# A two-layer hybrid encoder on one core: all attention runs with a lag of two units, and down tiles go between up tiles

## The edit

**Attention.** Both halves have AT two units after A1 and AV three, and AV now stands behind AW. AV writes the second "tb" bank at column 512 under semaphores of its own (`pv`, `o_read`). AT waits for the read of the sums ahead of it only where it is wider than 512 columns. In half 1 the three units in flight get three buffers for map 0 and share one for map 1.

**Feed forward.** From the seventh up tile on, each up tile is followed by two down tiles, so a group's first two come one up tile after the next group's third. A tile of down weights now holds both row blocks for 4 of a group's 8 down tiles. On DVE an up tile's two taps stand ahead of the product.

**Shares** are larger for the first output tile, norm transposes, mix transposes and first projection. **Opening:** SP loads the first weights after two of x's row blocks, ACT loads the constants (both layers in one transfer) after x's four copies, DVE prepares them in event PR, which comes one projection later.

```diff
@@
-LAG = (2, 1)
...
 def attend(l, h):
-    lag = LAG[h]
...
-    for u in range(UNITS + lag + 1):
+    for u in range(UNITS + 3):
         if u < UNITS:
             out.append(("A1", l, h, u))
-        if u > lag:
-            out.append(("AV", l, h, u - lag - 1))
         if 1 <= u <= UNITS:
             out.append(("AW", l, h, u - 1))
+        if u >= 3:
+            out.append(("AV", l, h, u - 3))
         if u < UNITS and h == 1 and unit_of(u)[0] == "b":
             out.append(("A2", l, h, u))
-        if lag <= u < UNITS + lag:
-            out.append(("AT", l, h, u - lag))
+        if 2 <= u < UNITS + 2:
+            out.append(("AT", l, h, u - 2))
...
-    out = [("H", l)] * h + up(0)
-    for g in range(1, GROUPS):
-        out += up(g)
-        if g == GROUPS - 1:
-            out.append(("UE", l, h))
-        out += down(g - 1)
-    return out + down(GROUPS - 1)
+    downs = [("D", l, h, g, d) for g in range(GROUPS) for d in range(KT)]
+    out = [("H", l)] * h
+    for n in range(2 * FT):
+        out += [("U", l, h, n // 2, n % 2, part) for part in range(PARTS)]
+        if n >= 6:
+            out += downs[2 * (n - 6):2 * (n - 5)]
+    return out + [("UE", l, h)] + downs[2 * (2 * FT - 6):]
...
-        return 4.0 if e[3] == "c0" else 0.5
+        return 5.0 if e[3] == "c0" else 0.5
     if kind == "LO":
-        return 3.0 if e[4] == 0 else 2.5
+        return 6.0 if e[4] == 0 else 2.5
     if kind == "O":
-        return 3.0 if e[3] == 0 else 0.5
+        return 4.0 if e[3] == 0 else 0.5
+    if kind == "M":
+        return 7.0 if e[3] == 0 else 2.0
...
-    if e[0] == "D" and e[4] == 0:
-        return [e + (j,) for j in range(2)]
+    if e[0] == "D" and e[4] % 4 == 0:
+        return [e]
...
-                    sp.dma_start(slot, w_down_v[l, :, 2 * tile[3] + tile[5], :]).then_inc(done, 16)
+                    c = tile[4] * P
+                    sp.dma_start(slot.rearrange("p (j c) -> p j c", j=2),
+                                 w_down_v[l, :, 2 * tile[3]:2 * tile[3] + 2, c:c + HALF]).then_inc(done, 16)
...
+            for t in range(HT):
+                sp.dma_start(x_in[0][:, t, :], x_rows[t]).then_inc(x_landed[t], 16)
+                if t == 1:
+                    fill(0)
+                    filled[0] = 1
...
                 pe.wait_ge(s["weights"], after(("AW", l, h, u), "weights"))
                 take(e)
+                if u >= 1 and width_of(h, u)[1] > HALF:
+
+                    pe.wait_ge(s["o_read"], after(("AV", l, h, u - 1), "o_read"))
...
-                take(e)
+                pe.wait_ge(s["tb_free"], after(("AT", l, h, u), "tb_free"))
+                if u >= 1:
+                    pe.wait_ge(s["o_read"], after(("AV", l, h, u - 1), "o_read"))
                 for b in range(width // P):
-                    mm = nc.tensor.matmul(wide("tb")[:, 0:HD], turned_w[h][:, b * P:(b + 1) * P], v_all[:, lo + b, at:at + HD],
+                    mm = nc.tensor.matmul(wide("tb")[:, HALF:HALF + HD], turned_w[h][:, b * P:(b + 1) * P], v_all[:, lo + b, at:at + HD],
...
                     nc.scalar.copy(x_hi[h][:, :, cut], src).then_inc(s[r + "_free"], 1)
+                    if (h, i) == (0, HT - 1):
+                        constants()
...
                     if kind_e == "A2":
+                        if u >= 1:
+                            dve.wait_ge(s["weights"], after(("AW", l, h, u - 1), "weights"))
...
                 elif kind == "PR":
+                    constants()
...
+                    taps(e)
                     if v == 0 and f > 0:
                         product(l, h, f - 1)
-                    taps(e)
```

More of the change, by code:

```diff
@@ L174, in stages @@
     bias = [("R", n) for n in range(12)]
-    out = [("X", 0, i) for i in range(HT)] + first[:2] + [("PR",)] + first[2:3] + bias[:6] + first[3:4] + bias[6:]
-    out += [("N", 0)] + first[4:6] + [("N", 1)] + first[6:9] + [("N", 2)] + first[9:11] + [("N", 3)]
+    out = [("X", 0, i) for i in range(HT)] + first[:3] + [("PR",)] + first[3:4] + bias[:6] + first[4:5] + bias[6:]
+    out += [("N", 0)] + first[5:6] + [("N", 1)] + first[6:9] + [("N", 2)] + first[9:11] + [("N", 3)]
     for n, e in enumerate(first[11:]):
@@ L225, in ring_of @@
         return "sb"
[L226 removed]
+    if kind == "AT":
         return "tb"
@@ L393, in ends @@
     if kind == "D":
-        return tile[:4] + (KT - 1,), "d_full"
+        return tile[:4] + (tile[4] + 3,), "d_full"
     if kind == "V":
@@ L627, in _ @@
             sp.dma_start(ident, identity[:, :]).then_inc(s["ident_in"], 16)
-            for t in range(HT):
-                sp.dma_start(x_in[0][:, t, :], x_rows[t]).then_inc(x_landed[t], 16)
             filled = [0]
```

110 lines of the change are left out of this document (56 added, 54 removed).

## What the kernel has to compute

```python
        h = x @ w_in[l]
        aq, ak, av, bq, bk, bv, cx = jnp.split(h, IN_OFFSETS, axis=-1)
...
        mixed = jnp.concatenate([oa, ob, oc], axis=-1) @ w_o[l]
        x = layer_norm(ALPHA * x + mixed, ln1_g[l], ln1_b[l])
        x = layer_norm(ALPHA * x + conv_gated_mlp(x, w_up[l], conv_w[l], conv_b[l], w_down[l]),
                       ln2_g[l], ln2_b[l])
```

```python
        p = jax.nn.softmax(jnp.where(mask, logits, NEG_INF), axis=-1)
        w = p[:, :, 0] - lam * p[:, :, 1]
        return jnp.einsum('bhqk,bkhe->bqhe', w.astype(v.dtype), v)
```

```python
    hc = conv_b + hp[:, 0:s] * conv_w[0]
    for i in range(1, CONV_WIDTH):
        hc = hc + hp[:, i:i + s] * conv_w[i]
    g, u = jnp.split(hc, 2, axis=-1)
    return (jax.nn.silu(g) * u) @ w_down
```

## Where the time went without the edit

| | us |
|---|---|
| device time, median of 3 runs | 2864.14 (2856.29 to 2866.09) |
| the profiled execution | 2857.7 |
| its span, first to last instruction | 2855.5 |
| TensorE's matmuls busy | 2537.2 (89%) |
| DVE, ACT, POOL busy | 1498.2, 829.9, 1286.9 |
| mean granted clock of TensorE | 0.946 of 2.4 GHz |

### Its profile

The page is one execution under the profiler, slowest core; times in us unless marked ns, Lnnn a source line. Parts: engine busy times, 40 slices in busy tenths (PEclk is TensorE's granted clock), DMA queues, the critical chain, the costliest instruction groups (busy, mean ns, idle before and its releaser), DMA issues.

```text
span 2855.5 us, 30205 instructions
## 1 busy us (share of the span) xinstructions
PE 2537.2 (89%) x11608; PEld 2028.2 (71%) x11608; DVE 1498.2 (52%) x2845; ACT 829.9 (29%) x1709; POOL 1286.9 (45%) x724
## 2 busy tenths in 40 slices
PE   5987897999988998999999989988888879899996
PEld 3765676777766777777777777766666767788885
DVE  4245536565555377246665377144455563656545
ACT  1032313444432122035453122033344421222211
POOL 3521243334334555564444545542343335566663
PEclk7997898999999999999999999999999999999998
DMA  4622322223222222442322223431222213233332
GB/s 129 200 83 59 92 74 74 78 74 85 83 69 60 81 81 68 132 119 83 100 76 67 81 74 96 120 91 55 75 78 82 60 45 96 89 96 115 105 90 74
DMA packets 336065, 249.01 MB, mean 87 GB/s; under 512 B 37358, under 2 KB 306994, under 8 KB 335922
## 3 DMA queue, kind: packets, MB, share of 16 engines
q1 hardware_dynamic: 310384, 210.99, 25.1%
q10 hardware_dynamic: 25538, 36.09, 4.8%
HBM read 226.32 MB, written 20.71 MB: 87 GB/s over the span
## 4 chain that ended last, share of the span: by engine, by line
PE 68%; DVE 17%; ACT 5%; issue 3%; DMA 2%; ACTq 2%; POOL 2%; SPq 0%; DVEq 0%
PE psum L709 40%; PE psum L933 13%; PE psum L803 5%; PE psum L739 3%; PE psum L760 2%; PE psum L791 2%; DVE conv L1299 2%; DVE conv L1302 2%; DVE room L1194 2%; ACT conv L1123 2%; POOL w_lo L687 1%; ACTq L969 1%; DMA w_raw<-in_w_o 1%; DVE room L1218 1%; DVE mid L1458 1%
## 5 line engine op out<-in xcount | busy, mean ns | idle before, releaser
L685 POOL CAST w_hi<-w_raw 128x1024 fp32r<-128x1024 f32 x360 | 404.4, 1123 | 1499.6 <-DMA w_raw<-in_w_up 849.6
L687 POOL TENSOR_TENSOR w_lo<-w_raw,w_hi 128x1024 fp32r<-128x1024 f32 x360 | 887.5, 2465 | 28.9
L709 PE MATMUL psum<-x_hi,w_hi 128*128 128x512 f32 x2048 | 855.6, 418 | 43.2 <-POOL w_lo L687 21.9
L709 PE MATMUL psum<-x_hi,w_lo 128*128 128x512 f32 x2048 | 820.0, 400 | 0.0
L709 PE MATMUL psum<-x_lo,w_hi 128*128 128x512 f32 x2048 | 819.2, 400 | 0.0
L709 PEld LDWEIGHTS psum<-x_hi,w_hi 128*128 128x128 f32 x2048 | 398.9, 195 | 136.3 <-POOL w_lo L687 29.0
L933 PE MATMUL psum<-hid,w_hi 128*128 128x512 f32 x1408 | 458.4, 407 | 11.9 <-DVE x_res L1501 11.7
L709 PEld LDWEIGHTS psum<-x_hi,w_lo 128*128 128x128 f32 x2048 | 396.6, 194 | 88.6
L709 PEld LDWEIGHTS psum<-x_lo,w_hi 128*128 128x128 f32 x2048 | 399.0, 195 | 75.0 <-issue 2.5
L1299 DVE SCALAR_TENSOR_TENSOR conv<-psum,prm_all,conv 128x511 f32<-128x511 f32 x176 | 131.7, 748 | 413.4 <-ACT conv L1123 413.3
L933 PEld LDWEIGHTS psum<-hid,w_hi 128*128 128x128 f32 x1408 | 264.4, 195 | 68.2 <-DVE x_res L1501 15.8
(11 more groups left out here) (126 smaller groups left out, 2379.1 us busy)
## 6 DMA issues: line engine op xcount, KB each, us to landing
w_raw<-in_w_up SPq DMA_DIRECT2D x176, 512.0 KB, 4.0
w_raw<-in_w_down SPq DMA_DIRECT2D x88, 512.0 KB, 3.5
w_raw<-in_w_in SPq DMA_DIRECT2D x36, 512.0 KB, 3.9
w_raw<-in_w_o SPq DMA_DIRECT2D x32, 512.0 KB, 4.0
qk_scratch<-stage_qk SPq DMA_DIRECT2D x48, 256.0 KB, 3.4
q_stack<-qk_scratch ACTq DMA_DIRECT2D x72, 128.0 KB, 2.7
k_stack<-qk_scratch ACTq DMA_DIRECT2D x36, 256.0 KB, 4.8
w_raw<-in_w_in SPq DMA_DIRECT2D x16, 384.0 KB, 3.4
```

Of the source, the lines that this page charges most:

```text
L685: nc.gpsimd.tensor_copy(w_hi[:, slot, :], w_raw[:, slot, :]).then_inc(s["w_high"], 1)
L687: nc.gpsimd.tensor_tensor(w_lo[:, slot, :], w_raw[:, slot, :], w_hi[:, slot, :].bitcast(F32), ALU.subtract).then_inc(s["w_ready"], 1)
L709: mm = nc.tensor.matmul(o, w, v[:, k, :], start=(k == 0 and w is wh and v is x_hi[h]), stop=(k == KT - 1 and w is wl))
```

## Measured

The kernel now needs 5.0% less time.

The changed kernel takes 2722.11 us in the median (2715.5 to 2726.71) against 2865.11 of the kernel before beside it: a ratio of 0.9504, 95% interval 0.9475 to 0.9533. The forecast was 2745 us; 143 us were gained where 119 were forecast. The profiled execution took 2722.3 us, its span 2720.5, at a mean granted clock of 0.963 (0.946 before). So the sign, the size and the range held. The experiments show that several of the reasons did not.

A forecast was written before the change was run, and what follows sets the result against it. TensorE was taken to bound the kernel, losing time to waits for DVE and ACT and to the clock. Terms of 144 us plus 30 of clock made 174; two thirds, 116, off 2857.7 gave 2742, as median 2745 us (2680 to 2815).

The forecast's parts named there:

- The sum: Whole kernel: 144 us of waits plus some 30 us of clock, 174 at face value; two thirds, 116 us, taken to arrive.
- The rival by which waits only move: Whole kernel: waits move rather than go, only a third of the gain arrives, 2800 us; chance 0.2.
- The sums' own bank: First halves: transposes no longer wait for DVE's read of the former sums; 22 us in layer 0, 12 in layer 1.
- Narrow units, 35 us by the lag: Second halves: a further unit before narrow units' transposes covers their waits for weights; all 35 us go (25 to 35).
- Wide units, no gain, 25 us worse at most: Second halves: wide transposes wait for DVE's read of the sums instead of weights; no gain (15 less to 25 more).
- lag of two in name only: Rival: wide units gain no real lag, the rest is offset by lost cover; no change, 2857 us, chance 0.05.
- Sums of second halves: Second halves: twice the dense matmuls before sums that wait for ACT's copy; 18 of 30.0 us go (10 to 25).
- Two down tiles behind each up tile: Feed forward: waits for DVE's x_res reads lose 9 of 11.7 us, those for POOL's weights 7 of 21.9.
- Shares: Mix and norm: more dense matmuls ahead of transposes; 15 of 19.9 us go at the mix, 13 of 34.7 at the norm.
- Opening: Kernel start: first dense matmul 15 to 21 us earlier, at 17 to 23 us; 13 us gained (2 more to 20 less).
- Clock, 30 us: Opening and three attention stretches: half of attention's waits gone returns a third of the clock's 85 us, some 30.
- The product behind the taps, nothing: DVE: weights come up to one product (0.87 us) later; costs nothing with 4 us of cover, 0.9 us where cover is gone.

## Review

### Why the prediction was right, and where not

*The sum.* The forecast took 116 of 174 us, two thirds, from the profiled execution; 135 came, 2857.7 to 2722.3, or three quarters and more. The rival by which waits only move was wrong for the whole and right inside it, as the points below show.

*The sums' own bank.* The step (22 + 12 us) was right that transposes of first halves no longer wait for the read, and undersized as to what the bank carries: with the change's order of DVE, sharing it costs 173 us. It left out that the sums would wait for the former sums' read themselves, 12.6 and 3.8 us. So layer 0's three waits are 29.6 us for the 39.2 of the earlier trace rows and 0.6 at the scores, 10 gained against 22, and layer 1's are 15.0 for the 16.0 of the earlier trace rows, 1 against 12. Layer 0's stage still fell by 25.6 us: its clock rose from 0.86 to 0.92, some 11 us by the prediction's own formula. The prediction also holds that wide units wait for the read because PSUM must be guarded by bank and not by address, for which it cites the Trainium skill (PSUM — Partial Sum Buffer, section on bank collisions). No run here can tell the two. In the shared bank the sums lie in columns that the transposes write too, and a wide unit's transposes also write the columns from 512 on, where the change puts the sums. An address would have called for the same wait, so the 22 us would not have gone by it.

*Narrow units, 35 us by the lag.* The waits went, all of them, but not by the lag: at the old lag 5.0 of the 35.2 us are left (0.3 and 4.7). The step read the earlier trace rows as weights that are late and need more cover. The same rows say why they are late: DVE stands 1.25 us for ACT's convolution first. That sums and read had moved behind the weights was counted as a cost for wide units and not as a gain for all. It gives two things at once: DVE makes the weights before it stands at the read, and on TensorE the sums, with their share of dense work, now lie between a unit's weights and its transposes. By the lists of events that makes about 8 dense matmuls at the old lag in layer 1's narrow units, for about 3 before. So it may be cover after all, got from another edit; no run parts the two. Whether the lag would have paid with the read still ahead was not tried.

*Wide units, no gain, 25 us worse at most.* 41.8 us of waits for the read (17.7 + 24.1) for 22.0 for weights: 20 worse, over the 10 to 12 us a stretch that the text gave and under the 30 that were to prove it wrong. The end of the range was the better guess. With the read behind the next unit's weights, a wide unit with a lag of two still waits for weights, only for its successor's: in 9 of the 14 waits of layer 1's second half (19.9 of the 24.1 us) the read ended within 0.8 us of them. For wide units the rival held that gave them a lag of two in name only.

*Sums of second halves.* 30.0 us of waits for the copy became 2.5 + 4.7, with 1.3 for the former read: 21 gained against 18. The step's reason, twice the cover, fits: with the sums ahead of the weights the cover is about 9 dense matmuls, and the waits are 30.2 and 31.0 us.

*Two down tiles behind each up tile, 9 + 7 us.* Wrong in sum: the waits for x_res rose from 11.7 to 15.0 us, and those for POOL fell from 21.9 to 15.2, but the old order is as fast.

*Shares, 15 + 13 us.* The norm's second transposes gained more than forecast (34.7 to 6.1 us; 30.8 with the old shares) and the mix less (19.9 to 13.4), and not by its shares, since with the old ones it waits 6.4. The time did not follow: the old shares are no slower. Dense matmuls that stand as cover in one place are taken from another, which the step did not charge.

*Opening, 13 us.* 17.0 us in the stage and some 6 to 8 in the whole.

*Clock, 30 us.* One minus the clock, times PE's busy time, in the four stretches that the prediction lists: 13, 12, 13 and 19 us, 56 in sum for 85 before: 29 back. The size holds; the levels that the text asked for, above 0.92 and 0.96, were just missed, at 0.92 in layer 0's first half and 0.95 in layer 1's second.

*The product behind the taps, nothing.* The plain error of the working: 34 us. The step asked only what is queued behind the product on DVE. It did not ask who reads it: ACT does, in order, ahead of the copies for the sums. That the time still came out near the forecast is in part luck. The errors cancelled: four terms that brought little (feed forward 16, shares 28) and this one against an attention that gained more than was summed.

### What to carry to other kernels

Before giving a late answer more cover, look at what its engine stands at just ahead of it: an instruction that waits for a third engine holds up all that is queued behind it. Moving that one back by a step was worth 56 us here, and 90 with the product put ahead again (183 with the old attention); the longer lag was worth nothing. Before believing the name that a wait is put down to, look at what that instruction itself stood behind. For every instruction that is moved, name its readers on other engines and what is queued behind *them*. And measure edits in pairs, and note what else an exchange in a common list moves: bank and order had no price of their own, the order moved on two engines at once, and cover given to one stage was taken from the next.

### What the hardware showed

The product on DVE, two inputs in SBUF of 128x512, takes 0.68 us in all 66 cases of the changed kernel in which no w_lo step of POOL overlaps it, and 1.52 us in the median, 2.84 at most, in the 22 in which one does. DVE's x_res step of the same size, with one input in PSUM, takes 0.68 us either way (101 overlap). The groups of the changed kernel, mean ns ahead of the second bar:

```profile
L1338 DVE TENSOR_TENSOR conv<-conv 128x512 f32<-128x512 f32 x88 | 81.4, 925 | 0.0
...
L1520 DVE TENSOR_TENSOR x_res<-psum,x_res 128x512 f32<-128x512 f32 x320 | 211.7, 681 | 29.7 <-PE psum L946 29.3
```

The Trainium skill (SBUF — State Buffer, section on the two separate sides) states that DVE with two SBUF inputs and a GpSimd operation that reads SBUF exclude each other for a whole instruction; these numbers agree. The weights have two such inputs as well: 61 of the 96 steps of L1233 now overlap a w_lo step, for 35 of L1218's before, and their mean rose from 1.08 to 1.43 us. How much of the change's remaining waits this carries was not tried.
